# A stage's semaphores cleared by GpSimd in one call beside the next stage, with one meeting of the engines between stages

### What does this kernel compute?

```python
h = x * (1 + sc_m) + sh_m
proj = h @ w_in
aq, ak, av, bqkv, bz, bb, ba, cq, ck, cv = jnp.split(proj, IN_SPLITS, axis=-1)
...
oa = swa_prompt(aq, ak, av, a_sinks)                       # sliding-window attention
...
ob, new_ssm = gated_delta(bq, bk, bv, gdec, beta, b_ssm_c, CHUNK if prompt else t)
...
oc = sb_prompt(cq, ck, cv)                                 # stick-breaking attention
...
mix = jnp.concatenate([oa, ob.astype(x.dtype), oc], axis=-1) @ w_out
x = layer_norm(ALPHA * x + g_m * mix, ln1_g, ln1_b)
h = x * (1 + sc_f) + sh_f
gconv, new_fbuf = causal_dwconv(h @ w_gate, ffn_c, ffn_conv_w)
f = (jax.nn.silu(gconv) * (h @ w_up)) @ w_down
x = layer_norm(ALPHA * x + g_f * f, ln2_g, ln2_b)
```

### Which lines change?

`signals` no longer registers a clear; it appends the handles to a list, `held`. Each stage takes two lists: `held`, to which its own semaphores go, and `done`, those of the stage before. After it has allocated its semaphores, and ahead of its block, it clears and frees all of `done` in one call, which GpSimd carries out. The `all_engine_barrier` that each stage registered is gone. `stores`, `w_loaded` and the last stage's semaphores are cleared in one call at the end of the program.

```diff
-def signals(nc, ctx, stage, names):
+def signals(nc, held, stage, names):
     handles = {n: nc.alloc_semaphore(f"{stage}_{n}") for n in names.split()}
-    ctx.callback(nc.clear_and_free_semaphores, list(handles.values()))
+    held += handles.values()
     return handles
...
+def clear_behind(nc, done):
+    nc.clear_and_free_semaphores(list(done))
...
-def stage_front(nc, stores, K, IN, OUT, S):
+def stage_front(nc, stores, K, IN, OUT, S, held, done):
...
     with ExitStack() as ctx:
-        ctx.callback(nc.all_engine_barrier)
...
-        x_loaded = [signal(nc, ctx, "front", f"x_loaded{r}") for r in range(XR)]
+        x_loaded = [signal(nc, held, "front", f"x_loaded{r}") for r in range(XR)]
...
+        clear_behind(nc, done)
         block = ctx.enter_context(nc.Block())
...
 def program(nc, IN, OUT, S):
     with ExitStack() as ctx:
+        first, front, window, middle, stick, last = [], [], [], [], [], []
...
-        build_constants(nc, K, IN)
-        stage_front(nc, stores, K, IN, OUT, S)
+        build_constants(nc, K, IN, first)
+        stage_front(nc, stores, K, IN, OUT, S, front, first)
...
-                stage_window(nc, K, M, IN, OUT, S)
-                stage_delta(nc, stores, K, M, IN, OUT, S)
+                stage_window(nc, K, M, IN, OUT, S, window, front)
+                stage_delta(nc, stores, K, M, IN, OUT, S, middle, window)
...
-            stage_stick(nc, K, IN, S, w_ring, w_loaded)
-        stage_own(nc, stores, K, IN, OUT, w_ring, w_loaded)
+            stage_stick(nc, K, IN, S, w_ring, w_loaded, stick, middle)
+        stage_own(nc, stores, K, IN, OUT, w_ring, w_loaded, last, stick)
+        clear_behind(nc, last)
```

More of the change, by code:

```diff
@@ L81, with signal @@
 PARAM_W = max(s.stop for s in PARAMS.values())
-def signals(nc, ctx, stage, names):
+def signals(nc, held, stage, names):
     handles = {n: nc.alloc_semaphore(f"{stage}_{n}") for n in names.split()}
-    ctx.callback(nc.clear_and_free_semaphores, list(handles.values()))
+    held += handles.values()
     return handles
-def signal(nc, ctx, stage, name):
-    return signals(nc, ctx, stage, name)[name]
+def signal(nc, held, stage, name):
+    return signals(nc, held, stage, name)[name]
+def clear_behind(nc, done):
+    nc.clear_and_free_semaphores(list(done))
 def row_broadcast(row, n=P):
@@ L102, in param, with build_constants @@
     return view if inner is None else view.rearrange("p (a b) -> p a b", b=inner)
-def build_constants(nc, K, IN):
+def build_constants(nc, K, IN, held):
     with ExitStack() as ctx:
-        ctx.callback(nc.all_engine_barrier)
-        s = signals(nc, ctx, "constants", "filled loaded")
+        s = signals(nc, held, "constants", "filled loaded")
         block = ctx.enter_context(nc.Block())
@@ L210, in stage_front @@
         ps_K = ps("ps_token", [P, 2, 512])
-        s = signals(nc, ctx, "front", "blank_ready pad_stored cond_blank cond_ready ada_used mod_rows_ready mod_turned mod_ready coefs_ready stats_done rstd_done "
+        s = signals(nc, held, "front", "blank_ready pad_stored cond_blank cond_ready ada_used mod_rows_ready mod_turned mod_ready coefs_ready stats_done rstd_done "
                              "xhat_ready turned modulated h_high_ready hT_ready high_ready low_ready unit_used "
@@ L214, in stage_front @@
                              "last_kept x0_kept")
-        x_loaded = [signal(nc, ctx, "front", f"x_loaded{r}") for r in range(XR)]
-        w_loaded = [signal(nc, ctx, "front", f"w_loaded{r}") for r in range(RAW)]
-        ada_loaded = [signal(nc, ctx, "front", f"ada_loaded{r}") for r in range(ADA)]
-        conv_stored = [signal(nc, ctx, "front", f"conv_stored{r}") for r in range(CONV)]
+        x_loaded = [signal(nc, held, "front", f"x_loaded{r}") for r in range(XR)]
+        w_loaded = [signal(nc, held, "front", f"w_loaded{r}") for r in range(RAW)]
+        ada_loaded = [signal(nc, held, "front", f"ada_loaded{r}") for r in range(ADA)]
+        conv_stored = [signal(nc, held, "front", f"conv_stored{r}") for r in range(CONV)]
         ck_stored = [stores[f"ck_stored{c}"] for c in range(2)]
@@ L222, in stage_front @@
         s["rows_stored"] = stores["rows_stored"]
-        late_half = signal(nc, ctx, "front", "late_half_modulated")
+        late_half = signal(nc, held, "front", "late_half_modulated")
+        clear_behind(nc, done)
         block = ctx.enter_context(nc.Block())
@@ L776, in _, with stage_window @@
             dve.tensor_tensor(x0T[:], x0T[:], wide("ln_in_b"), ALU.add)
-def stage_window(nc, K, M, IN, OUT, S):
+def stage_window(nc, K, M, IN, OUT, S, held, done):
     BEFORE = HALO_TILE - 1
@@ L807, in stage_window @@
         ps_O = ps("ps_window_out", [P, 512])
-        s = signals(nc, ctx, "window", "sink_loaded v_loaded cache_loaded s_sink_loaded blank_ready q_ready sink_placed scores_done "
+        s = signals(nc, held, "window", "sink_loaded v_loaded cache_loaded s_sink_loaded blank_ready q_ready sink_placed scores_done "
                              "bias_ready exps_done p_ready turned turned_copied_dve turned_copied_act out_done mix_copied "
@@ L1058, in softplus_part, with stage_stick @@
     return act.activation(e, e, ACT.Ln, bias=1.0)
-def stage_stick(nc, K, IN, S, w_ring, w_loaded):
+def stage_stick(nc, K, IN, S, w_ring, w_loaded, held, done):
     H, PAIRS, PIECE = C_HEADS, 2, 512
@@ L1124, in stage_stick @@
         ps_S = ps("ps_shared", [P, PIECE])
-        s = signals(nc, ctx, "stick", "ones_ready future_ready z_done keep_done left_done turned copied step_ready "
+        s = signals(nc, held, "stick", "ones_ready future_ready z_done keep_done left_done turned copied step_ready "
                              "unit_done mix_ready new_loaded s_masks_ready q_ready filled emptied "
                              "s_left_done s_weight_done part_added")
-        loaded = [signal(nc, ctx, "stick", f"kv_loaded{g}") for g in range(GROUPS)]
-        sk_loaded = [signal(nc, ctx, "stick", f"past_k_loaded{j}") for j in range(PAST // PIECE)]
-        sv_loaded = [signal(nc, ctx, "stick", f"past_v_loaded{j}") for j in range(PAST // PIECE)]
+        loaded = [signal(nc, held, "stick", f"kv_loaded{g}") for g in range(GROUPS)]
+        sk_loaded = [signal(nc, held, "stick", f"past_k_loaded{j}") for j in range(PAST // PIECE)]
+        sv_loaded = [signal(nc, held, "stick", f"past_v_loaded{j}") for j in range(PAST // PIECE)]
+        clear_behind(nc, done)
         block = ctx.enter_context(nc.Block())
@@ L1538, in build_delta_masks, with stage_delta @@
     pool.drain()
-def stage_delta(nc, stores, K, M, IN, OUT, S):
+def stage_delta(nc, stores, K, M, IN, OUT, S, held, done):
     STEPS = TILES + 1
@@ L1597, in stage_delta @@
         SS, GC, SEQ_SUM = 0, 2 * H, 4 * H
-        s = signals(nc, ctx, "delta", "rows_loaded blank_ready a_log_exp halves_ready masks_ready "
+        s = signals(nc, held, "delta", "rows_loaded blank_ready a_log_exp halves_ready masks_ready "
                              "squares_ready soft_in_ready soft_ready g_ready norms_done logs_ready sums_done fac_log_ready "
@@ L1604, in stage_delta @@
                              "s_state_done s_state_ready kT_blank")
-        kv_ahead = signal(nc, ctx, "delta", "kv_ahead")
+        kv_ahead = signal(nc, held, "delta", "kv_ahead")
         s["state_stored"] = stores["state_stored"]
-        loaded = [signal(nc, ctx, "delta", f"d_loaded{b}") for b in range(SLOTS)]
+        loaded = [signal(nc, held, "delta", f"d_loaded{b}") for b in range(SLOTS)]
+        clear_behind(nc, done)
         block = ctx.enter_context(nc.Block())
@@ L2474, with stage_own @@
 HID_W = WIDE - HALO
-def stage_own(nc, stores, K, IN, OUT, w, w_loaded):
+def stage_own(nc, stores, K, IN, OUT, w, w_loaded, held, done):
     RAW, SPLIT, BUF = OWN_RAW, 3, 2
@@ L2503, in stage_own @@
         ps = ctx.enter_context(nc.psum_tensor("ps_own", [P, 8, 512], F32))
-        s = signals(nc, ctx, "own", "busy_ready blank_ready mix_high_ready mix_split x0_scaled ones_ready coefs_ready high_ready low_ready "
+        s = signals(nc, held, "own", "busy_ready blank_ready mix_high_ready mix_split x0_scaled ones_ready coefs_ready high_ready low_ready "
                              "unit_used x1_ready mean_done centred_ready squares_ready var_done rstd_done normed_ready "
@@ L2839, in program @@
     with ExitStack() as ctx:
-        stores = signals(nc, ctx, "out", "rows_stored ck_stored0 ck_stored1 tok_stored0 tok_stored1 tok_stored2 state_stored own_stored")
+        first, front, window, middle, stick, last = [], [], [], [], [], []
+        stores = signals(nc, last, "out", "rows_stored ck_stored0 ck_stored1 tok_stored0 tok_stored1 tok_stored2 state_stored own_stored")
         K = sbuf(nc, ctx, {"ident": [P, P], "ones": [P, P], "params": [P, PARAM_W], "mod": [P, KINDS, DC, 2],
@@ L2851, in program @@
                 M = delta_masks(nc, masks)
-                stage_window(nc, K, M, IN, OUT, S)
-                stage_delta(nc, stores, K, M, IN, OUT, S)
```

(9 more changed lines are left out.)

### Where does the old version spend its time?

How to read it: one execution, slowest core, us unless ns; L and a number is a source line. 1 busy time by engine, 2 the same in 40 slices (tenths; PEclk the granted TensorE clock), 3 DMA queues, 4 the chain that set the end, 5 groups by cost and what they waited for, 6 DMA issues and landing times. The chain is left out here.

```text
span 1177.5 us, 34649 instructions; the slowest of 8 cores (1166.8 to 1177.5 us)
## 1 busy us (share of the span) xinstructions
PE 1021.5 (87%) x14654; PEld 892.6 (76%) x14654; DVE 681.8 (58%) x1422; ACT 483.2 (41%) x1098; POOL 276.2 (23%) x507
## 2 busy tenths in 40 slices
PE   3689999998999456899989899986798999999995
PEld 1467878778999335888888887773467789999994
DVE  2477584864824453565666657544775567777343
ACT  0346263562324131244444434333355455555332
POOL 0010110110010253555464646412310040000000
PEclk9789999999999785699999999997798989999998
DMA  8777977744463212011111120003902435555532
GB/s 261 214 227 218 249 228 234 189 148 134 119 176 111 52 17 59 3 31 47 37 41 40 36 56 19 22 17 102 269 16 75 124 95 174 165 176 164 164 105 41
DMA packets 72633, 136.99 MB, mean 116 GB/s; under 512 B 12288, under 2 KB 41792, under 8 KB 72480
## 3 DMA queue, kind: packets, MB, share of 16 engines
q1 hardware_dynamic: 69152, 123.83, 37.2%
q10 hardware_dynamic: 2336, 8.46, 2.6%
q0 software_dynamic: 992, 2.50, 0.6%
HBM read 120.92 MB, written 13.95 MB: 115 GB/s over the span
## 5 line engine op out<-in xcount | busy, mean ns | idle before, releaser
L423 PE MATMUL ps_feature<-hT_high,w_in_high 128*128 128x512 f32 (+2 forms) x440 | 151.8, 345 | 5.1 <-DVE hT_low L635 4.2
L424 PE MATMUL ps_feature<-hT_low,w_in_high 128*128 128x512 f32 (+2 forms) x440 | 149.4, 339 | 0.0
L425 PE MATMUL ps_feature<-hT_high,w_in_low 128*128 128x512 f32 (+2 forms) x440 | 148.5, 338 | 0.0
L2716 DVE TENSOR_TENSOR own_w_low<-const_ring,own_w_high 128x1024 fp32r<-128x1024 f32 x74 | 90.9, 1230 | 71.3 <-ACT own_w_high L2640 71.3
L2560 PE MATMUL ps_own<-own_in_high,own_w_high 128*128 128x290 f32 (+1 forms) x416 | 126.2, 303 | 3.5 <-DVE own_in_low L2772 3.3
L1784 POOL TENSOR_TENSOR d_minus_L<-d_matrices,delta_level_T 128x384 f32<-128x384 f32 x100 | 98.0, 1001 | 116.4 <-DVE d_matrices L2343 116.4
L2561 PE MATMUL ps_own<-own_in_low,own_w_high 128*128 128x290 f32 (+1 forms) x416 | 123.7, 297 | 0.0
L2562 PE MATMUL ps_own<-own_in_high,own_w_low 128*128 128x290 f32 (+1 forms) x416 | 123.1, 296 | 0.0
L2640 ACT ACTIVATE own_w_high<-const_ring 128x1024 fp32r<-128x1024 f32 x74 | 78.3, 1059 | 92.8 <-PE ps_own L2562 52.6
L504 ACT ACTIVATE w_in_high<-w_in_ring 128x1024 fp32r<-128x1024 f32 (+2 forms) x57 | 56.3, 997 | 99.4 <-DMA w_in_ring<-in_w_in 52.7
L423 PEld LDWEIGHTS ps_feature<-hT_high,w_in_high 128*128 128x128 f32 x440 | 84.0, 191 | 15.4 <-issue 6.1
(11 more groups left out here) (398 smaller groups left out, 2479.2 us busy)
## 6 DMA issues: line engine op xcount, KB each, us to landing
const_ring<-in_w_ada SPq DMA_DIRECT2D x48, 512.0 KB, 8.7
w_in_ring<-in_w_in SPq DMA_DIRECT2D x45, 512.0 KB, 7.1
const_ring<-in_w_gate SPq DMA_DIRECT2D x22, 512.0 KB, 3.6
const_ring<-in_w_up SPq DMA_DIRECT2D x22, 512.0 KB, 3.6
const_ring<-in_w_down SPq DMA_DIRECT2D x22, 512.0 KB, 3.7
x_tile<-in_x_prompt ACTq DMA_DIRECT2D x16, 512.0 KB, 5.7
scratch_convT<-conv_sum SPq DMA_DIRECT2D x18, 256.0 KB, 3.4
d_convT<-scratch_convT SPq DMA_DIRECT2D x33, 128.0 KB, 2.3
```

What stands on the lines that cost most here:

```text
L423: pe.matmul(out, high[:, cols], h_high, start=(k == 0), stop=False)
L424: pe.matmul(out, high[:, cols], h_low, start=False, stop=False)
L425: last = pe.matmul(out, low[:, cols], h_high, start=False, stop=(k == DC - 1))
L2716: dve.tensor_tensor(w_low[:, u % SPLIT], w[:, u % RAW], w_high[:, u % SPLIT].bitcast(F32), ALU.subtract).then_inc(s["low_ready"], 1)
```

### How fast was the old version?

| | us |
|---|---|
| time, median of 3 (lowest to highest) | 1184.84 (1179.23 to 1185.62) |
| time of the profiled execution | 1179.36 |
| its span on the slowest core | 1177.5 |
| spans of the 8 cores | 1166.8 to 1177.5 |
| TensorE busy (matmul) | 1021.5 (87%) |
| VectorE busy | 681.8 (58%) |
| ScalarE busy | 483.2 (41%) |
| GpSimd busy | 276.2 (23%) |

### Faster or slower?

New time over old: 0.9925, so faster.

The changed kernel takes 1171.67 us (median of 13 runs, the lowest 1169.24), the kernel before, run beside it on the same chip, 1180.28 us (the lowest 1177.37). The ratio is 0.9925, with a 95% interval of 0.9906 to 0.9945: faster by 0.75%, or 0.0075 x 1180 = 8.9 us (6.5 to 11.1). The ratio leaves out slow executions, in which one die ran at a lower granted clock, so it differs a little from the quotient of the medians.

What follows compares the result with a forecast made beforehand. The prediction took the hand-over between stages as the bound: 9.0 us of stand-still, less 1 us for new clears, plus nearly 1 us at the end, gave 1184.84 - 9 = 1176 us, 8 times in 10 between 1170 and 1181.5.

Steps and rivals of the forecast that it cites:

- What bounds the hand-over: Between stages: all engines stand still from first to second meeting, six stretches totalling 9.0 us, all on the path.
- The clears are most of it: Between the two meetings: mostly GpSimd's separate clears, after front 17 over 2.4 us, about 0.15 us each with drain.
- What the new clear costs: Ahead of GpSimd's first work of each stage: one clear of 0.2 to 0.4 us, 1 us taken off in all.
- The end of the program: At the program's end: nearly 1 us added to the gain for the single clear there.
- The sum: Whole kernel: 9.0 us of stretches, less 1 us for new clears, plus nearly 1 us at the end, about 9 us.
- The rival: Stage openings: one call stays many clears, only bare meetings of some 0.3 us each saved, 1183 us; no separate chance.

### Why was the prediction right, and where its terms were off?

The main cause of the gain is the end of a stand-still of all engines between the stages. In the kernel before, GpSimd's separate clears stood between two meetings of all engines, and the time from the first meeting to the second was 0.4, 2.9, 0.6, 1.8, 2.7 and 0.6 us, 9.0 in all. After the change the engines that need nothing from GpSimd go on at once (in window and stick, ScalarE and SyncE start within 0.1 us of the one meeting), and the kernel is 8.9 us faster (ratio 0.9925, 0.9906 to 0.9945).

- **What bounds the hand-over.** The prediction said that the stretch between the meetings is on the path whichever engine is slow inside a stage. Right where it was long: TensorE's first matmul after the meeting moved up by 2.9 us in window, and the first of the output projection by 2.7 us, about as much as the stretch that went. The busy time of matmul stayed the same (1021.5 and 1023.0 us).
- **The clears are most of it.** Right: with the single call but both meetings, the stand-still was 4.4 us in place of 9.0, and the kernel was still faster than before by 0.52% (0.26 to 0.78%). Taking the second meeting away as well let GpSimd start window only 0.24 us sooner, and ScalarE and SyncE 0.7. Dropping only the second meeting, with the many clears kept, gave 0.67% (0.3 to 1.03%). The two figures sum to more than the whole (0.75%), though not clear of their intervals: either part takes away much of the same stand-still.
- **What the new clear costs.** The prediction took off 1 us in all, on the ground that GpSimd opens the chain, above all in the last stage, where TensorE first waits for a tile that GpSimd fills (`own_busy`). The place was wrong. With no clear ahead of that tile the output projection's first matmul still came 3.1 us after the meeting, because VectorE's split of the mix (into a high and a low part) ends that wait. The clear costs where GpSimd does open the stage. In stick TensorE gained 1.1 us of a stretch of 1.8. In delta a stretch of 0.6 us went, but GpSimd started only 0.1 us earlier, and so did SyncE's first load behind it (2.14 and 2.04 us after the meeting). Window waits for the load of the sinks, 2.9 us after the meeting, and hides the clear. The call is also longer than the 0.2 to 0.4 us assumed: GpSimd starts 0.5 to 0.8 us after the meeting between the large stages, and 0.08 us after it with no clear ahead.
- **The end of the program.** Here the prediction added nearly 1 us for the single clear to the 0.6 us of the last stretch. That is too much: from the last meeting to the end the kernel took 1.6 us and takes 0.6, 1.0 us in all.
- **A term that was missing.** When the output projection began, TensorE's granted clock was 0.50 on all eight cores before the change and 1.00 after it. Own's first matmul of the projection came 2.67 us earlier after the meeting, but its 48th 3.35 us, 0.7 more (medians of the 8 cores). The prediction had no term for the clock.
- **The sum.** Front's first load starts 0.4 us earlier and delta's 0.1. With the first matmuls of window (2.9), stick (1.1) and the output projection (2.7), and 1.0 at the end, that is 8.2 us, and 8.9 with the 0.7 of the clock. Predicted were 9, and measured 8.9 (6.5 to 11.1). That the two numbers are so close is partly luck: the end was put 0.6 us too high and the 0.7 of the clock left out, and these two nearly cancel. The forecast of 1176 us was above the 1171.67 us measured because the runs it started from had a median of 1184.84 us, and the runs beside the changed kernel 1180.28.
- **The rival.** It was that the one call still becomes many clears and the openings wait for GpSimd as before. The one call became 1 or 2 clears at each hand-over. The mechanism is real, though: with every semaphore cleared in a call of its own and one meeting, GpSimd opened the stages from window on 3.8 to 9.3 us after the meeting, and the kernel took 1187.37 us against 1176.62 us before (ratio 1.0094).

What stays open: once one of the two parts of the change is made, whether the other still brings time cannot be read from the times. The whole change has a ratio of 0.9925, the second meeting dropped alone 0.9933 and the clears merged alone 0.9948, and their intervals overlap. The openings say yes: against the second meeting dropped alone, the whole change is earlier by 0.5 us in window, 1.0 in stick and up to 2.2 in own; against the clears merged alone, by 0.9 us in window (medians of the 8 cores), 0.2 in stick and 0.8 in own.

### What carries over to other kernels?

Read a hand-over of stages as the time from the last meeting's semaphore to the first instruction of each engine: whatever stands between two meetings of all engines holds up every one of them, however idle the engine that does it. Housekeeping of one engine can move beside the next stage, but it is free only as long as it ends before the slowest other thing that opens that stage; so merge it first, then move it. Price it by what the first matmul waits for: one call's 0.5 us was hidden in own, and its 0.7 us was paid in stick. Then look at TensorE's granted clock behind the hand-over, since a shorter wait can also change the speed of the matmuls that follow.

### What did the runs show of the hardware?

- A clear costs mostly by the call, and less by the semaphore. A clear of one semaphore took 44 ns, and the one clear of front's 45 semaphores 282 ns. But cleared one by one, each behind a drain of 41 ns (medians), these 45 let GpSimd start window only 6.9 us after the meeting, against 0.56 with the one call; in stick, behind 61, it started at 9.3 us, where the one call was two clears of 113 and 283 ns.
- A second meeting with nothing to wait for costs little: with the one call between the meetings GpSimd started 0.79 to 0.80 us after the first in window, without the second one 0.56, a difference of 0.24 us.
- TensorE's granted clock at the opening of own was 0.50 to 0.72 on the eight cores before (in the 2.4 us from 3.4 us after the meeting) and stayed at 1.00 after. 0.50 is the lower of its two levels, 1.2 GHz, and 1.00 the upper, 2.4 GHz; a value between them is a stretch with both. Idle time alone did not decide it. With the change, after 1.69 us without a matmul, the six matmuls on `own_busy` took 1.47 us at a granted clock of 1.00. With both meetings and the one call they took 2.74 us on core 3, after 1.93 us idle. With one meeting and the many clears they took 2.74 us after 3.60 us on one core (granted clock 0.50 in that stretch), while another core, with one of the six missing from its records, was granted 1.00 after at most 3.86 us idle.
- What the lower clock cost differed. In the kernel before, the projection's 48th matmul came up to 2.0 us later than its first one explains (median 0.7). With both meetings and the one call it cost nothing: that matmul came 10.4 us after the second meeting and the first one 3.1 us, as with the change after the one meeting.
